# A two-layer hybrid decoder: weight splits one unit earlier, the mixing norm behind its products, and long products grouped

**Trace summary.** How to read it: one execution, slowest core, us unless ns; L and a number is a source line. 1 busy time by engine, 2 the same in 40 slices (tenths; PEclk the granted TensorE clock), 3 DMA queues, 4 the chain that set the end, 5 groups by cost and what they waited for, 6 DMA issues and landing times. The chain is left out here.

```text
span 1003.8 us, 14481 instructions
## 1 busy us (share of the span) xinstructions
PE 957.8 (95%) x4976; PEld 797.1 (79%) x4976; DVE 639.1 (64%) x917; ACT 521.6 (52%) x982; POOL 45.2 (5%) x82
## 2 busy tenths in 40 slices
PE   5999999899899999999899999997999989999998
PEld 4788888778677788888778888886886768888886
DVE  5566666666776666666665666666677665666664
ACT  5555555554565555555544555555456654555552
POOL 2000000003100000000010000000121100000000
PEclk9999999989999999999999999999999999999999
DMA  8555555651043655555554555556401445555551
GB/s 291 208 189 189 188 188 188 203 174 42 8 144 123 210 189 188 188 188 188 192 196 165 187 187 187 187 186 223 147 1 38 153 146 176 188 188 188 187 187 58
DMA packets 45812, 166.98 MB, mean 166 GB/s; under 512 B 5168, under 2 KB 5168, under 8 KB 45776
## 3 DMA queue, kind: packets, MB, share of 16 engines
q1 hardware_dynamic: 44208, 160.98, 48.1%
q0 software_dynamic: 1424, 4.99, 1.5%
q10 hardware_dynamic: 144, 0.52, 0.1%
HBM read 165.42 MB, written 1.05 MB: 166 GB/s over the span
## 5 line engine op out<-in xcount | busy, mean ns | idle before, releaser
L686 DVE TENSOR_TENSOR wlo<-raw,whi 128x1024 fp32r<-128x1024 f32 x304 | 370.7, 1224 | 144.2 <-ACT whi L406 144.1
L1076 PE MATMUL UV<-acts,whi 128*128 128x512 f32 x1280 | 455.5, 398 | 0.0
L1080 PE MATMUL UV<-acts,wlo 128*128 128x256 f32 x1280 | 359.2, 281 | 0.0
L406 ACT ACTIVATE whi<-raw 128x1024 fp32r<-128x1024 f32 x304 | 317.0, 1050 | 5.9 <-DMA raw<-stream 5.8
L1076 PEld LDWEIGHTS UV<-acts,whi 128*128 128x128 f32 x1280 | 240.5, 188 | 58.6
L1080 PEld LDWEIGHTS UV<-acts,wlo 128*128 128x128 f32 x1280 | 241.7, 189 | 3.1
L1028 PE MATMUL A<-whi,ht_hi 128*128 128x512 f32 x352 | 141.0, 401 | 9.2 <-DVE ht_lo L744 9.2
L1031 PE MATMUL A<-wlo,ht_hi 128*128 128x512 f32 x352 | 140.0, 398 | 0.0
L1032 PE MATMUL A<-whi,ht_lo 128*128 128x512 f32 x352 | 139.1, 395 | 0.0
L454 ACT ACTIVATE ht_hi<-work 128x256 fp32r<-128x256 f32 x80 | 33.4, 417 | 130.0 <-DVE work L739 130.0
L1028 PEld LDWEIGHTS A<-whi,ht_hi 128*128 128x128 f32 x352 | 67.4, 191 | 26.1 <-DVE ht_lo L744 10.5
(11 more groups left out here) (140 smaller groups left out, 841.1 us busy)
## 6 DMA issues: line engine op xcount, KB each, us to landing
raw<-stream SPq DMA_DIRECT2D x304, 512.0 KB, 3.3
gain<-norm_gains POOLq DMA_DIRECT2D x8, 512.0 KB, 4.9
out<-x SPq DMA_DIRECT2D x2, 512.0 KB, 2.6
sgain<-small_gains POOLq DMA_DIRECT2D x2, 324.0 KB, 5.2
x<-x_in SPq DMA_DIRECT2D x1, 512.0 KB, 3.3
x<-x_in ACTq DMA_DIRECT2D x1, 512.0 KB, 8.1
cs<-rope POOLq DMA_DIRECT2D x1, 128.0 KB, 6.3
cgain<-col_gains POOLq DMA_DIRECT2D x2, 1.0 KB, 6.0
```

What stands on the lines that cost most here:

```text
L406: act.activation(whi_half(unit, half), raw[:, n % RAW, :], ACT.Copy).then_inc(hi_done, 1)
L686: dve.tensor_tensor(wlo_half(unit, half), raw[:, n % RAW, :], whi_half(unit, half).bitcast(F32), ALU.subtract).then_inc(split_done, 1)
L1076: first = pe.matmul(UV[c][:, j, :], whi_half(unit, j)[:, w], acts[:, :, k, :], start=k == 0, stop=False, skip_group_check=True)
L1080: last = pe.matmul(UV[c][:, j, 0:SEQ], wlo_half(unit, j)[:, w], act_hi[:, :, k, :], start=False, stop=k == KD - 1, skip_group_check=True)
```

**Starting point.**

| | before |
|---|---|
| median of 3 runs | 1006.14 us (1004.83 to 1012.81) |
| profiled execution, its span | 1005.56 us, 1003.8 us |
| mean granted clock of TensorE | 0.991 |
| TensorE busy | 957.8 us, 95% |
| VectorE, ScalarE, GpSimd busy | 639.1, 521.6, 45.2 us |
| one weight half: high part, low part | 1050 ns (ScalarE), 1224 ns (VectorE) |
| after the 3.08 us wait that ends at 200.95 us | seven products from 202.56 us on start 0.43 us apart, later ones 0.23 us |

**Computes.**

```python
def swiglu(t, w_gate, w_up, w_down):
    return (jax.nn.silu(t @ w_gate) * (t @ w_up)) @ w_down

for l in range(2):
    x = x + 0.5 * swiglu(rmsnorm(x, ffn1_norm[l]), ...)        # width 2816
    h = rmsnorm(x, mix_norm[l])
    c_q, c_kv, k_pe, q_s, k_s, v_s = split(h @ w_in[l])
    ...   # c_q, c_kv, q_s, k_s and the heads are RMS-normed again; two attentions
    x = x + concat(rmsnorm(out_a), rmsnorm(out_b)) @ w_o[l]
    x = x + 0.5 * swiglu(rmsnorm(x, ffn2_norm[l]), ...)
```

**Patch.** Splits in the feed-forward groups and at the seams go one unit further ahead (at + 3 to at + 5 in place of at + 2 to at + 4), and fewer of them stand between the operations on h in a block's first and last groups. In a column block all eight 512-column products come first and then the eight 256-column ones. The residual sum is added in two halves, each with its own signal. The mixing norm's gain is applied by column after x itself was transposed; its per-row factor is applied later, as a scale of the copies and in the epsilon of the norms that follow. At the end of a feed-forward block the transposes of x stand before the last two down products in the first block, and those of the next layer's normed rows behind them in the second.

```diff
 def columns(l, f, g, c, j, i=0, freed=0, amid=None):
+    half_split(unit, j, i)
+    for k in range(KD):
+        last = pe.matmul(UV[c][:, j, :], whi_half(unit, j)[:, k * P:(k + 1) * P], acts[:, :, k, :], ...)
...
+    if amid:
+        amid()
+    for k in range(KD):
+        last = pe.matmul(UV[c][:, j, 0:SEQ], wlo_half(unit, j)[:, k * P:(k + 1) * P], act_hi[:, :, k, :], ...)
-    for k in chunks:
-        first = pe.matmul(UV[c][:, j, :], whi_half(unit, j)[:, w], acts[:, :, k, :], ...)
-        last = pe.matmul(UV[c][:, j, 0:SEQ], wlo_half(unit, j)[:, w], act_hi[:, :, k, :], ...)
...
 # VectorE, last group of a feed-forward block (ScalarE's alike)
     gate_sum(l, f, g, 0)
-    split(at + 2, 0)
+    split(at + 3, 0)
     up_sum(l, f, g, 0)
-    split(at + 2, 1)
     wide_product(l, f, g, 0)
     h_low(l, f, g, 0)
-    split(at + 3, 0)
     split(at + 3, 1)
     gate_sum(l, f, g, 1)
     split(at + 4, 0)
-    split(at + 4, 1)
     up_sum(l, f, g, 1)
     wide_product(l, f, g, 1)
     h_low(l, f, g, 1)
-    split(at + 5, 0)
-    split(at + 5, 1)
+    split(at + 4, 1)
...
 def add_to_x(l, s, t):
+    for b in range(2):
+        w = slice(b * 512, (b + 1) * 512)
+        dve.wait_ge(sum_ready, sum_no(l, s, t, b))
+        dve.scalar_tensor_tensor(x[:, t, w], A[t][:, b, :], 1.0 if s == 1 else 0.5, x[:, t, w], ...)
...
+def mix_norm_gain(l, t):
+    for b in range(2):
+        dve.wait_ge(xt_ready, 2 * norm_no(l, 1, t) + b + 1)
+        dve.tensor_tensor(xg half b, UV[t][:, b, :], spread(mix_gain[:, l, 4 * b:4 * b + 4], P), ALU.mult)
...
 # VectorE, first block to mixing
     add_to_x(l, 0, 0)
+    split(mix + 2, 0)
+    mix_norm_gain(l, 0)
+    norm_lo(l, 1, 0)
+    split(mix + 2, 1)
+    add_to_x(l, 0, 1)
     split(mix + 3, 0)
-    norm_apply(l, 1, 0)
-    norm_lo(l, 1, 0)
-    add_to_x(l, 0, 1)
     split(mix + 3, 1)
...
 # TensorE, end of a feed-forward block
     down(l, f, g - 1, 1, 1)
-    down(l, f, g, 0, 1, freed=1)
     if f == 0:
         transpose_norm(l, 1, 0)          # now of x itself
-    elif l + 1 < DEPTH:
-        transpose_norm(l + 1, 0, 0)
+    down(l, f, g, 0, 1, freed=1)
     down(l, f, g, 1, 1)
+    if f == 1 and l + 1 < DEPTH:
+        transpose_norm(l + 1, 0, 0)
```

More of the change, by code:

```diff
@@ L110, in freed_before, with hybrid_trunk @@
     return FREED[last[-1]] if last else 0
-def hybrid_trunk(nc, x_in, stream, norm_gains, small_gains, col_gains, rope, out):
+def hybrid_trunk(nc, x_in, stream, norm_gains, mix_cols, small_gains, col_gains, rope, out):
     with ExitStack() as ctx:
@@ L140, in hybrid_trunk @@
         kpe_g = attn[:, D - ROPE:D]
+        kpe = heads(attn[:, 512:512 + TB * ROPE], TB)
+        xg = xn
         swa_raw = xn[:, 384:D]
@@ L200, in hybrid_trunk @@
         xt_ready = sem("xt_ready")
+        xg_ready = sem("xg_ready")
+        cols_loaded = sem("cols_loaded")
         act_hi_done = sem("act_hi_done")
@@ L251, in norm_no, with xn_no, gain_no, sum_no @@
             return (l * NORMS + k) * TB + t
[L253 to L260, removed]
+        def xn_no(l, k, t):
+            return ((l * 3 + {0: 0, 2: 1, 3: 2}[k]) * TB + t) * 2
+        def gain_no(l, k):
+            return 2 * l + (k == 2) + 1 if k != 3 else l + 1
+        def sum_no(l, s, t, b):
+            return ((l * 3 + s) * TB + t) * 2 + b + 1
+        def x_for(l, k, t, b):
+            return 2 * t + b + 1 if (l, k) == (0, 0) else 2 * TB + (
+                sum_no(l - 1, 2, t, b) if k == 0 else sum_no(l, {1: 0, 3: 1}[k], t, b))
         def ffn_no(l, f, t):
@@ L313, in _ @@
             for t in range(TB):
-                sp.wait_ge(x_ready, TB + sum_no(DEPTH - 1, 2, t))
-                sp.dma_start(out[t * P:(t + 1) * P, :], x[:, t, :]).then_inc(stored, 16)
-            sp.wait_ge(stored, 16 * TB)
+                for b in range(2):
+                    w = slice(b * 512, (b + 1) * 512)
+                    sp.wait_ge(x_ready, 2 * TB + sum_no(DEPTH - 1, 2, t, b))
+                    sp.dma_start(out[t * P:(t + 1) * P, w], x[:, t, w]).then_inc(stored, 16)
+            sp.wait_ge(stored, 16 * TB * 2)
         @block.gpsimd
@@ L351, in norm_rstd @@
             def norm_rstd(l, k, t):
-                pool.wait_ge(ss_ready, norm_no(l, k, t) + 1)
-                w = 2 if k == 2 else 1
-                rstd(rs_x[:, t, 0:w], ss_x[:, t, 0:w], rstd_ready)
+                n, rs = 2 * norm_no(l, k, t), rs_x[:, t, 0:1]
+                if k == 2:
+                    pool.wait_ge(ss_ready, n + 2)
+                    rstd(rs_x[:, t, :], ss_x[:, t, :], consts[:, 1, 0:2], rstd_ready)
+                    return
+                pool.wait_ge(ss_ready, n + 1)
@@ new lines, in norm_rstd @@
+                step(pool.tensor_tensor(rs, ss_x[:, t, 0:1], consts[:, 1, 0:1], ALU.add))
+                pool.wait_ge(ss_ready, n + 2)
+                step(pool.tensor_tensor(rs, rs, ss_x[:, t, 1:2], ALU.add))
+                if k != 1:
+                    pool.tensor_tensor(rs, rs, consts[:, 0, 0:1], ALU.pow).then_inc(rstd_ready, 1)
+                    return
+                step(pool.tensor_tensor(eps_x[:, t, :], rs.to_broadcast([P, 10]), consts[:, 1, :], ALU.mult))
+                step(pool.tensor_tensor(rs, rs, consts[:, 0, 0:1], ALU.pow))
@@ L393, in _ @@
                         norm_rstd(l, k, t)
-                    if k == 2 and l + 1 < DEPTH:
-                        next_gain(l + 1, 0)
+                    if l + 1 < DEPTH:
+                        pool.wait_ge(xn_ready, xn_no(l, k, 1) + 2)
+                        load_gain(l + 1, 0 if k == 2 else 3)
         @block.scalar
@@ L459, in ffn_group @@
                 gate_copy(l, f, g, 0, i)
-                split(at + 2, 0, i)
+                split(at + 3, 0, i)
                 silu_wide(l, f, g, 0, i)
                 up_copy(l, f, g, 0, i)
-                split(at + 2, 1, i)
+                split(at + 3, 1, i)
                 h_high(l, f, g, 0, i)
-                split(at + 3, 0, i)
+                split(at + 4, 0, i)
                 gate_copy(l, f, g, 1, i)
-                split(at + 3, 1, i)
+                split(at + 4, 1, i)
                 silu_wide(l, f, g, 1, i)
                 up_copy(l, f, g, 1, i)
-                split(at + 4, 0, i)
+                split(at + 5, 0, i)
                 h_high(l, f, g, 1, i)
-                split(at + 4, 1, i)
+                split(at + 5, 1, i)
             def last_group(l, f):
@@ L478, in last_group @@
                 gate_copy(l, f, g, 0)
-                split(at + 2, 0)
+                if more:
+                    split(at + 3, 0)
                 silu_wide(l, f, g, 0)
                 up_copy(l, f, g, 0)
-                split(at + 2, 1)
+                if more:
+                    split(at + 3, 1)
                 h_high(l, f, g, 0)
-                if more:
-                    split(at + 3, 0)
-                    split(at + 3, 1)
                 gate_copy(l, f, g, 1)
@@ L503, in ffn @@
                     split(at + 1, 0)
+                if f == 1 or l == 0:
+                    split(at + 1, 1)
                 norm_squares(l, k, 1)
                 if f == 1 or l == 0:
-                    split(at + 1, 1)
+                    split(at + 2, 0)
                 norm_hi(l, k, 1)
+                silu_block(l, f, 0)
                 if f == 1 or l == 0:
-                    split(at + 2, 0)
                     split(at + 2, 1)
+                ht_high(l, f, 0)
                 split(at + 3, 0)
-                silu_block(l, f, 0)
                 split(at + 3, 1)
-                ht_high(l, f, 0)
+                silu_block(l, f, 1)
                 split(at + 4, 0)
-                silu_block(l, f, 1)
+                ht_high(l, f, 1)
                 split(at + 4, 1)
-                ht_high(l, f, 1)
+                split(at + 5, 0)
+                split(at + 5, 1)
                 ffn_group(l, f, 1)
@@ L612, in _ @@
                 ffn(l, 0)
-                norm_squares(l, 1, 0)
+                split(mix + 2, 0)
+                split(mix + 2, 1)
                 split(mix + 3, 0)
                 norm_hi(l, 1, 0)
+                norm_squares(l, 1, 0)
                 split(mix + 3, 1)
+                split(mix + 4, 0)
+                norm_hi(l, 1, 1)
                 norm_squares(l, 1, 1)
-                split(mix + 4, 0)
                 split(mix + 4, 1)
-                norm_hi(l, 1, 1)
                 split(mix + 5, 0)
@@ L676, in _ @@
                     norm_squares(l + 1, 0, 0)
+                    split((l + 1) * LU + 2, 0)
+                    split((l + 1) * LU + 2, 1)
                     norm_hi(l + 1, 0, 0)
@@ L689, in add_to_x @@
             def add_to_x(l, s, t):
[L691 to L694, removed]
+                for b in range(2):
+                    w = slice(b * 512, (b + 1) * 512)
+                    dve.wait_ge(sum_ready, sum_no(l, s, t, b))
+                    dve.scalar_tensor_tensor(x[:, t, w], A[t][:, b, :], 1.0 if s == 1 else 0.5, x[:, t, w],
```

(97 more changed lines are left out.)

78 lines of the change are left out of this document (43 added, 35 removed).

**Outcome.** Change in run time: -2.6%.

The changed kernel takes 979.36 us (median of four runs, 974.59 to 984.89) against 1005.49 us: a ratio of 0.9737, 95% interval 0.9697 to 0.9777. The profiled execution took 982.73 us, with a span of 980.8 us; it was one of the two in which the granted clock was 0.989 (982.7 and 984.9 us), while the other two had 0.996 and 1.000 (976.0 and 974.6 us).

What follows compares the result with a forecast made beforehand. The prediction took TensorE to bound the kernel, busy for 957.8 of 1003.8 us. Its terms, 7 + 12 + 2 = 21 us saved, gave 985 us, with a range of 970 to 1000.

Steps and rivals of the forecast that it cites:

- closer products: Column blocks: grouped, a long and short product should cost about 0.346 us, not 0.354; about 10 us, counted as 7.
- shorter waits: Stage seams: of TensorE's 25 us of waits for normed rows, low part of h and h, 12 gained.
- 2 us of clock: Behind the seam waits: 2 us more from the clock, which falls there (0.43 us a product in place of 0.23).
- The other side: Splits one unit ahead wait before h: half a microsecond in each of 40 groups, 1026 us; slower by over 1%: 0.05.

**Why the prediction was right in its sum and wrong in its parts.**

The forecast was 985 us, 21 less than before, from three terms: 7 us by closer products, 12 us of shorter waits, 2 us of clock. The kernel became 26 us faster by the medians, and the profiled span 23.0 us shorter.

**The main cause: TensorE waits less at the seams,** where one stage ends and the next begins. Its idle time fell from 46.0 to 24.8 us, 21.2 of the 23.0 us. The waits for h (the gated product of gate and up, and its low part), 4.7 and 9.2 us, went to nothing, and those for normed rows from 11.2 us (without the start) to 2.4. The forecast named these waits and what stands in front of them, but counted only 12 us. The mechanism was right and the size too small: all waits of TensorE together fell by 19.8 us, from 41.4 to 21.6. The cost of a split in front of h was put at 2.3 us of work. But at the end of the first block the splits delayed the sum of gate, which came 4.0 us after gate's products and comes 0.7 us after them now, and then the norm too: between the addition to x and the norm one more split stood, which itself waited 2.16 us for its high part.

Four runs show what carries this. With three or four splits put back in front of h the idle time rose by 10 us and the kernel took 987.4 us, at a clock that cost it next to nothing. With the transposes of x held until the reciprocal root was there, 3.5 us of waits came back and the idle time rose by 4 us. With four splits moved behind h in the kernel before, and nothing else of the change, the idle time stayed (46.9 us): 5.4 us less before h, 5.1 us more for normed rows. So the place of the splits alone does not do it. That what was missing there is the lead, splits one unit further ahead, is likely, but not shown, as that run lacked the halved addition, the new norm and the new order at a block's end as well. And with the products' order undone, the changed kernel kept its whole gain (972.6 to 976.6 us at a clock of 0.996 to 0.998, against 974.6 and 976.0). So of the 21.2 us, 10 are shown to hang on the splits' place and 4 on the transposes that no longer wait for the root; no run divides the other 7.

**The step that failed: closer products.** The forecast took 0.354 us for an alternating pair (one long product of 512 columns, one short of 256) and 0.346 for a grouped one, and counted 7 us. The pair did fall to 0.3475 us, and grouping alone made the kernel before some 6 us faster (999.75 against 1005.79 us). But in the changed kernel the twelve down products of a half group went from 2.745 to 2.81 us, so that a half group (two column blocks, of 16 pairs, and these twelve) went only from 8.385 to 8.373 us: 1 us in all, not 7. What took it back is where arrays lie. The change put a new array of 64 bytes a partition in front of h and the work arrays and took one of 512 bytes out behind them; with the new small arrays in the gap, and every large array where it was, a half group took 8.308 us, as with grouping alone, and the kernel 969.1 us (969.5 at a clock of 0.996, where the changed kernel took 976.0). That the splits run one unit further ahead, the rival cause, was still so in that run. The forecast had read the loss of an alternating pair as a property of the order; at the moved addresses two alternating blocks took 5.55 us, no more than two grouped ones (5.56).

By the Trainium skill, "SBUF — State Buffer", section "SBUF: two separate sides", TensorE, ScalarE and VectorE's own ports never wait on anyone. The measured 8.373 against 8.308 us stands beside that: here the addresses move TensorE's rate, and by what path no run of this case shows.

**The clock.** 2 us were expected back, because products behind a long wait start 0.43 us apart in place of 0.23. At the seams more than that came back. In the kernel before, these stretches ran below full clock (us, then busy time of TensorE, its weight loads, VectorE, ScalarE and GpSimd, the granted clock, DMA share and GB/s):

```profile
195.00:205.00 10.00, 6.92 (x25) 5.22 (x25) 8.57 (x11) 4.97 (x9) 0.00 (x0) 0.87 0.71 245
205.00:215.00 10.00, 7.95 (x30) 6.32 (x30) 5.78 (x7) 4.78 (x7) 0.74 (x2) 0.79 0.36 125
500.00:510.00 10.00, 6.74 (x23) 4.96 (x24) 6.64 (x9) 3.59 (x6) 2.35 (x5) 0.83 0.73 258
700.00:710.00 10.00, 6.31 (x25) 5.10 (x25) 6.02 (x7) 4.72 (x7) 0.74 (x2) 0.83 0.36 109
```

By estimate (ten microseconds at 0.87 lose 1.3, and so on) that cost 1.3 + 2.1 + 1.7 + 1.7 = 6.8 us; at the same seams of the changed kernel the clock is 1.00. Yet its profiled execution as a whole shows no gain, 0.989 against 0.991: it lost about 8.3 us elsewhere, in the attention of the first layer. Two others of the four executions had 0.996 and 1.000 and took 976.0 and 974.6 us; in thirteen runs of the kernel before the clock never came above 0.993. So there is a gain, and it is not in every execution.

**The other side.** Splits that stand waiting in front of h in every group would, by the forecast, have made 1026 us. They don't: in the steady part both engines do the same work at the same distances as before, and a half group did not become longer.

So the sum came out near the measured time because a term that was 6 us too large met one that was 8 us too small, which was luck. With only one of the two at its measured size the sum would have been 991 or 977 us, and either lies within the stated 970 to 1000.

**What to carry to other kernels.**

Where work for the next stage shares an in-order engine with the last steps of this one, get ahead by one unit in the steady part, where there is slack, and spend it at the seam. Here the new order without the lead, and without the rest of the change, saved no idle time, and the lead with the old order left 10 us of it. Price a seam by the whole chain on each engine, since a piece of work in the way delays every step behind it. When a matmul-bound kernel gains or loses an array, measure the distance between matmul starts far from the seams again: an allocation that shifts large arrays can take back what an edit gave.

**What the runs showed of the hardware that was not expected.**

A shift of arrays in SBUF, some by 64 bytes forward and others by 448 back, changed TensorE's rate in a stretch where it waits for nothing: a half group of the same 44 products took 8.308 us at the old addresses and 8.373 us at the new ones when grouped, and 8.385 (in the kernel before) and 8.346 us when alternating. So which order is better went with the addresses.

The same waits of 0.69, 1.15 and 1.4 us in the attention of layer 0 were followed by a halved clock in the profiled execution of the changed kernel, and by none in the kernel before, where the ten microseconds that lie alike (260.15 to 270.15) have the same 6.75 us of TensorE busy and the clock stayed at 1.00 then and in the ten behind them. Stretches of the changed kernel (columns as above):

```profile
250.00:260.00 10.00, 6.75 (x50) 5.39 (x48) 8.14 (x24) 5.56 (x20) 1.84 (x2) 0.97 0.01 2
260.00:270.00 10.00, 10.00 (x25) 4.84 (x24) 3.82 (x7) 3.29 (x9) 0.90 (x2) 0.50 0.14 52
270.00:280.00 10.00, 10.00 (x43) 7.33 (x42) 5.67 (x13) 6.43 (x15) 0.00 (x0) 0.67 0.16 52
```

Behind a stretch in which TensorE was busy for 6.75 of 10 us it ran at half clock, 1.2 GHz, for ten whole microseconds and part of the next ten, though it was busy throughout. By estimate this costs 10 x 0.5 + 10 x 0.33 = 8.3 us, about the distance between 982.7 and 974.6 us. By the Trainium skill, "TensorE: Matmul & The Clock Gate", section "What's actually happening", the clock has only two levels, 1.2 and 2.4 GHz; the 0.50 here and the 1.00 of other stretches agree, and 0.67 reads as a mean over both. Why the clock fell in one execution and not in the other no run here shows.
